# Expert stage of a decoder layer in float32: rows stationary and two experts in two column tiles, fixed expert order, six experts' weights resident

## The chip, the cores and the metric

The kernel runs on one core of one Trainium2 chip. The time is the device time of the program in microseconds (us), the median of the runs. The core has TensorE (PE, matmuls; PEld is its weight load), VectorE (DVE), ScalarE (ACT), GpSimd (POOL), SyncE (SP) and 16 DMA engines.

## What is computed

One decoder layer over 1024 prompt rows and 64 sample rows (T = 1088 rows of D = 1024): a gated delta rule mixer and a pooling mixer, cross-attention to 256 memory rows, and a mixture of experts. Everything is float32. The change touches the last part:

```python
def hier_moe(x, w_rg, w_re, w_gate, w_up, w_down):
    xf = x.reshape(T, D)
    g_sel = jnp.argmax(xf @ w_rg, axis=-1)                    # one group of 8
    e_logits = (xf @ w_re).reshape(T, 8, 8)                   # of the chosen group:
    top_v, top_i = lax.top_k(e_logits_of_group, 2)            # two of its 8 experts
    e_w = softmax(top_v) * group probability
    # rows of each expert are collected in blocks
    def block_fn(toks, e):
        xb = xf[toks]
        h = silu(xb @ w_gate[e]) * (xb @ w_up[e])             # 1024 -> 256
        return h @ w_down[e]                                  # 256 -> 1024
    # every row's two results are added, times their weights
```

64 experts have three matrices of 1 MiB (1.049 MB) each: 201.3 MB of weights. 2176 row assignments (2 x 1088) spread over 64 experts, 34 each on average.

## The kernel before

`build` runs six stages, each a block that all engines enter and leave together: `phase_a` and `phase_b` (projections, pooling, delta rule), `phase_c` (output projection, cross-attention, layer norms, router logits; it writes the rows `x2d` to DRAM), `phase_r` (routing), `phase_d` (experts), `phase_e` (weighted sum and the last layer norm).

`phase_r`: VectorE finds group and experts of each row by one-hot masks. TensorE counts how many earlier rows chose the same expert (two banks of ranks and a bank of totals). From the totals VectorE works out how many blocks of 64 rows each expert needs (L1875 to L1879), the first slot of each (`base`, L1880), and each row's slot (L1881 to L1886), then `M.dest` (L1887). GpSimd scatters the row numbers to `row_tok` in DRAM with 18 indirect DMAs (L1790). The list is read back, transposed on TensorE and kept as `idx_all`, one column for each block. A table `blk_d` in DRAM holds the expert of each block and the number of rounds. SyncE then reads this table and loads the weights of the first three blocks (`load_experts`, L1913 to L1917), the first right away, the others when the scatter is done.

`phase_d` is a loop of rounds with three blocks each (`RND` = 3), since the number of blocks depends on the routing. A block has 64 rows of one expert:

- GpSimd copies a column of `idx_all` (L1978) and gathers the block's rows from `x2d` into `xg` (L1980).
- TensorE `turn`: eight 64x128 transposes (L1995, L1997) to PSUM; ScalarE copies them to `xT` (L2045).
- TensorE `hidden` (L2008): the weights are stationary, 128x128 each, and the 64 rows move: 2 matrices x 2 column halves x 8 chunks = 32 matmuls with 64 moving columns.
- ScalarE tanh (L2049) and two VectorE steps (L2090, L2093) make the gated hidden values `hh`, with the hidden dimension on the partitions.
- TensorE `down` (L2019): 64 columns of `hh` are stationary, `wd` moves: 2 halves x 2 chunks = 4 matmuls with 512 moving columns, delayed by a block or two (`due`).
- ScalarE and VectorE copy a half each (L2054, L2081), and ScalarE's queue writes 64 rows to `y_rows` (L2058).
- SyncE refills the three weight slots: gate and up of slot j when `hidden` of the block before in that slot is done, `wd` when its `down` is done.

A float32 matmul of the source is two instructions on TensorE, a transpose is one. Each has a weight load.

`phase_e` gathers for each row its two results from `y_rows` by `M.dest` and adds, normalises and writes them.

Of the kernel before, what the change touches and what calls it, by code (L numbers as in the profile page):

```python
# [32 lines left out]
CW = 4  # L33
# [18 lines left out]
NBLK = (2 * T + E * (BLK - 1)) // BLK  # L52
RND = 3
NBLK = -(-NBLK // RND) * RND
LEAD = RND - 1
SLOTS = (LEAD + NBLK) * BLK
MIN_SLOTS = LEAD * BLK + 2 * T
FILL_ROWS = (SLOTS - MIN_SLOTS) // H
# [45 lines left out]
def routing_constants():  # L104
# [5 lines left out]
             row * np.arange(NBLK // RND) * RND, i[:, None]]  # L110
# [8 lines left out]
RC_ROUND = RC_START + NMAX  # L119
RC_PART = RC_ROUND + NBLK // RND  # L120
# [7 lines left out]
def phase_a(nc, A, O, M):  # L128

    with ExitStack() as ctx:  # L130
# [21 lines left out]
        prow = sb("prow", [R_ALL, P])  # L152
# [7 lines left out]
        pw_a = sb("pw_a", [P, 2, PM - 1 + SEQ])  # L160
        pw_as = sb("pw_as", [P, 2, NB, PM - 1 + DS])
# [459 lines left out]
def phase_b(nc, A, O, M):  # L621

    with ExitStack() as ctx:
# [56 lines left out]
        def _(sp):  # L680
# [6 lines left out]
            def body(h, zload, load):  # L687
# [23 lines left out]
                rows = M.y_rows[bass.ds(h * FILL_ROWS + MIN_SLOTS, FILL_ROWS), :].rearrange("(c p) d -> p c d", p=FILL_P)  # L711
# [1007 lines left out]
def phase_r(nc, A, O, M):  # L1719


    with ExitStack() as ctx:
# [12 lines left out]
        starts = rc[:, RC_START:RC_START + NMAX]  # L1735
        rounds = rc[:, RC_ROUND:RC_ROUND + NBLK // RND]
# [10 lines left out]
        big = sb("big", [P, E, NMAX])  # L1747
# [3 lines left out]
        one = sb("one", [P, E])  # L1751
        destf = sb("destf", [P, 2, NT])
        bexp = sb("bexp", [P, 1])
        bexpi = sb("bexpi", [P, 1], I32)
        npf = sb("npf", [P, NBLK // RND])
        npi = sb("npi", [P, 1], I32)
        zero = sb("zero", [BLK, LEAD + NBLK], I32)
        rowsf = sb("rowsf", [NBLK, BLK])
        rowsi = sb("rowsi", [NBLK, BLK], I32)
# [8 lines left out]
        @block.sync  # L1768
        def _(sp):
            sp.dma_start(rc[:, :], A["rconst"]).then_inc(rc_in, 16)  # L1770
            sp.dma_start(tok[:, :], A["tokens"]).then_inc(tok_in, 16)
            sp.wait_ge(zeroed, 1)
            sp.dma_start(M.row_tok.rearrange("(p n) o -> p (n o)", p=BLK), zero[:, :]).then_inc(table_zero, 16)
            sp.wait_ge(tab_ready, 1)
            sp.dma_start(M.blk_d[0:NBLK, :], bexpi[0:NBLK, :]).then_inc(tab_out, 16)
            sp.dma_start(M.blk_d[NBLK:NBLK + 1, :], npi[0:1, :]).then_inc(tab_out, 16)
# [18 lines left out]
        def _(act):  # L1795
# [5 lines left out]
            act.dma_start(rowsi[:, :], M.row_tok[LEAD * BLK:, :].rearrange("(b n) o -> b (n o)", n=BLK)).then_inc(rows_in, 16)  # L1801

        @block.tensor
        def _(pe):
# [10 lines left out]
            nc.tensor.transpose(bank[3][0:BLK, 0:NBLK], rowsf[:, :], M.ident[0:NBLK, 0:NBLK]).then_inc(from_pe, 1)  # L1815

        @block.vector
        def _(dve):
# [11 lines left out]
            def first_hot(out, x, best, iota, m, scratch, idx):  # L1830

                over = iota.unsqueeze(1).to_broadcast((P, NT, m))
                link(v.tensor_tensor(scratch, x, wide(best, m), ALU.is_equal))
                link(v.scalar_tensor_tensor(scratch, scratch, -float(m), over, ALU.mult, ALU.add))
                link(v.tensor_reduce(idx, scratch, AX_X, ALU.min))
                link(v.tensor_scalar(idx, idx, float(m), None, ALU.add))
                link(v.tensor_tensor(out, over, wide(idx, m), ALU.is_equal))
# [16 lines left out]
            first_hot(oh[:, 0], em[:, :, :], s1[2][:, :], iota64, E, e3[1][:, :, :], s1[1][:, :])  # L1854
            link(v.scalar_tensor_tensor(em[:, :, :], oh[:, 0], -2.0 * FAR, em[:, :, :], ALU.mult, ALU.add))
            link(v.tensor_reduce(s1[3][:, :], em[:, :, :], AX_X, ALU.max))
            first_hot(oh[:, 1], em[:, :, :], s1[3][:, :], iota64, E, e3[1][:, :, :], s1[1][:, :])
# [4 lines left out]
            for t in range(1, NT):  # L1862
# [12 lines left out]
            link(v.tensor_tensor(big[:, :, :], cnt[:, :].unsqueeze(2).to_broadcast((P, E, NMAX)),  # L1875
                                 starts.unsqueeze(1).to_broadcast((P, E, NMAX)), ALU.is_gt))
# [415 lines left out]
```

## Time and profile before

| | us |
|---|---|
| median of 3 runs | 3500.65 |
| lowest and highest run | 3489.74 and 3501.04 |
| span of the profiled execution (first to last instruction) | 3495.8 |
| expert stage, first gather to last output landed | 2517.5 to 3413 |
| last stage | 82 |

The time of the profiled execution is known by its span alone; the median of the runs is 4.85 us above it.

How to read the rows. A page of the profile gives the span. Stretches: after the bounds come the length, then for PE, PEld, DVE, ACT and POOL the busy us and the number of instructions in brackets, then TensorE's granted clock as a share of full speed (1.00 is 2.4 GHz, 0.50 is 1.2 GHz), the mean busy share of the 16 DMA engines, and GB/s moved. Timeline: start, duration, engine, line of the kernel, operation, output<-input, stationary tile, moving tile, count; in square brackets the idle time before it and what ended it. Instructions in a row are merged, so the pace of one is the time to the next row's start divided by the count. Waits: the waiting queue, the releaser, us in total, times, longest. An engine's queue is written SPq, ACTq. DMA issues: issuing engine, count, KB each, median us to landing. DMA queues: packets, MB, and the share of the 16 engines' time; q1 is SyncE's, q10 ScalarE's, q0 GpSimd's.

### The profile page before, as it was taken

What the parts mean: (1) busy time and instruction counts of PE and PEld (TensorE: products, weight loads), DVE (VectorE), ACT (ScalarE), POOL (GpSimd) and SP (SyncE); (2) the same over time, 40 slices, a digit from 0 to 9 for tenths busy, and PEclk for the clock granted to TensorE, in tenths of its full rate; (3) what the DMA queues carried; (4) which work ended last, traced back from release to release, by engine and by line L of the source; (5) the groups of instructions that cost most, each with busy time, mean ns of one, the idle gap of its engine ahead of it and who ended that gap; (6) DMA issues with size and microseconds to landing.
All of it is one profiled execution on the core that took longest, in us unless ns stands there. A gap on an engine that the chain in (4) does not pass through costs nothing. (4 is left out here: it accounts for less than half of the span.)

```text
span 3495.8 us, 38970 instructions
## 1 busy us (share of the span) xinstructions
PE 3112.4 (89%) x14930; PEld 2051.3 (59%) x14930; DVE 856.3 (24%) x1452; ACT 714.2 (20%) x1338; POOL 464.3 (13%) x465
## 2 busy tenths in 40 slices
PE   7999999999999999999679998888199999999990
PEld 6454456565656656575634455566077777777770
DVE  0011232525253443434222001211200110011016
ACT  2011121313222322313122112222011111111016
POOL 0000012111111212020213001110200000000005
PEclk7999999999999999999879998987589999999995
DMA  4201110202111020201051211022358777777756
GB/s 160 83 27 45 34 37 14 55 13 55 39 34 49 18 56 12 56 6 38 1 194 68 80 48 37 25 88 85 123 190 297 274 269 293 290 282 269 279 214 221
DMA packets 144620, 389.33 MB, mean 111 GB/s; under 512 B 13273, under 2 KB 81738, under 8 KB 119185
## 3 DMA queue, kind: packets, MB, share of 16 engines
q1 hardware_dynamic: 130115, 342.32, 28.1%
q0 software_dynamic: 8320, 26.23, 2.5%
q10 hardware_dynamic: 6126, 19.95, 1.5%
q8 instruction: 42, 0.69, 0.1%
q14 instruction: 17, 0.14, 0.0%
HBM read 332.73 MB, written 55.97 MB: 111 GB/s over the span
## 5 line engine op out<-in xcount | busy, mean ns | idle before, releaser
L745 PE MATMUL b_ring<-xT,win 128*128 128x512 f32 (+1 forms) x1920 | 684.4, 497 | 14.3 <-DMA win<-in_w_in 7.5
L745 PEld LDWEIGHTS b_ring<-xT,win 128*128 128x128 f32 x1920 | 309.0, 196 | 221.0 <-issue 199.8
L2008 PEld LDWEIGHTS d_h<-xT_e,wg_e 128*128 128x128 f32 x2112 | 253.8, 196 | 53.5 <-issue 53.5
L2019 PE MATMUL d_y<-wd_e,hh 128*64 128x512 f32 x544 | 280.2, 664 | 0.0
L2008 PE MATMUL d_h<-xT_e,wg_e 128*128 128x64 f32 x2112 | 262.9, 283 | 0.0
L2008 PE MATMUL d_h<-xT_e,wu_e 128*128 128x64 f32 x2112 | 259.5, 281 | 0.0
L2008 PEld LDWEIGHTS d_h<-xT_e,wu_e 128*128 128x128 f32 x2112 | 253.9, 196 | 0.0
L1077 POOL TENSOR_TENSOR off<-ea_a,const 128x512 f32<-128x512 f32 (+1 forms) x136 | 147.8, 1099 | 156.8 <-PE b_bank L827 123.7
L2019 PEld LDWEIGHTS d_y<-wd_e,hh 128*64 128x64 f32 x544 | 76.3, 150 | 149.6 <-issue 144.9
L836 PEld LDWEIGHTS b_bank<-Zs,X 128*128 128x128 f32 (+1 forms) x800 | 100.9, 194 | 73.8 <-issue 62.2
L1401 PE MATMUL c_bank<-w,mT 128*128 128x512 f32 (+1 forms) x288 | 127.5, 602 | 17.0 <-DMA w<-in_w_out 17.0
L1171 DVE TENSOR_TENSOR XT<-XT,b_bank 128x512 f32<-128x512 f32 (+1 forms) x112 | 69.4, 620 | 280.9 <-PE b_bank L836 280.9
L2090 DVE SCALAR_TENSOR_TENSOR th<-th,d_h 128x128 f32<-128x128 f32 x66 | 19.0, 288 | 480.2 <-ACT th L2049 480.2
L997 ACT COPY Zs<-b_bank 128x512 f32<-128x512 f32 (+1 forms) x112 | 59.6, 532 | 368.7 <-PE b_bank L827 368.7
L1401 PE MATMUL c_bank<-w,oTt 128*128 128x512 f32 (+1 forms) x288 | 127.6, 602 | 1.6 <-ACT oTt L1606 1.3
L1444 PE MATMUL c_bank<-xT,w 128*128 128x512 f32 (+1 forms) x384 | 126.3, 492 | 3.0 <-ACT kT L1572 2.2
L2081 DVE COPY yb<-d_y 64x512 f32<-64x512 f32 x68 | 46.4, 682 | 328.8 <-PE d_y L2019 328.8
L836 PE MATMUL b_bank<-Zs,X 128*128 128x128 f32 (+1 forms) x800 | 118.3, 289 | 8.7 <-ACT Zs L997 8.7
L336 PE MATMUL a_bank<-xT,wp 128*128 128x512 f32 (+1 forms) x384 | 124.8, 486 | 0.0
L336 PE MATMUL a_bank<-xT,wg 128*128 128x512 f32 (+1 forms) x384 | 124.6, 486 | 0.0
L827 PE MATMUL b_bank<-XT,off 128*128 128x128 f32 (+1 forms) x800 | 120.2, 292 | 2.6 <-DVE XT L1166 1.7
L1651 POOL TENSOR_TENSOR xo<-r,lng 128x1024 f32<-128x1024 f32 (+1 forms) x18 | 42.3, 2347 | 595.2 <-DVE r L1687 424.3
(368 smaller groups left out, 3806.0 us busy)
## 6 DMA issues: line engine op xcount, KB each, us to landing
wg_e<-in_w_gate SPq DMA_DIRECT2D x66, 1024.0 KB, 8.1
wu_e<-in_w_up SPq DMA_DIRECT2D x66, 1024.0 KB, 10.1
wd_e<-in_w_down SPq DMA_DIRECT2D x66, 1024.0 KB, 5.7
win<-in_w_in SPq DMA_DIRECT2D x40, 512.0 KB, 3.7
y_rows<-yb ACTq DMA_DIRECT2D x68, 256.0 KB, 7.1
y_rows<-const SPq DMA_DIRECT2D x8, 2080.0 KB
x_rows<-xo SPq DMA_DIRECT2D x16, 512.0 KB, 2.9
w<-in_cache_mem_k SPq DMA_DIRECT2D x8, 1024.0 KB, 7.0
```

The source lines that it names most:

```text
L336: mm = nc.tensor.matmul(b[:, 0:n], w[:, k, c * P:(c + 1) * P], M.xT[:, k, at:at + n], start=(k == 0), stop=(k == KC - 1))
L745: m = mm(ring[pos % 2][:, 0:n], win[:, f, k, :], M.xT[:, k, at:at + n], start=(k == 0), stop=(k == KC - 1))
L827: m = mm(b2[:, c * P:c * P + n], off[0:n, lev % 2, c, :], rhs, start=True, stop=True)
L836: m = mm(b3[:, c * P:c * P + n], X[0:n, c, :], Zs[0:n, c, 0:n], start=True, stop=True)
L997: a.copy(Zs[0:n, 0:nch, 0:n], grid(b2)).then_inc(ac_s, 1)
L1077: g_.tensor_tensor(off[0:n, lev % 2, 0:nch, 0:n], Am[0:n, 0:nch, 0:n], cols(M.level[:, lev, :]), ALU.mult).then_inc(pl_s, 1)
L1171: v.tensor_tensor(XT[0:n, 0:nch, 0:n], XT[0:n, 0:nch, 0:n], grid(b3), ALU.subtract).then_inc(dv_s, 1)
L1401: m = mm(bank[2 * (i % 2) + half][0:n, :], lhs(k), w[:, k, half * 512:(half + 1) * 512], start=(k == 0), stop=(k == KC - 1))
L1444: m = mm(bank[6 + u % 2][:, 0:n], w1[:, k, c * P:(c + 1) * P], M.xT[:, k, at:at + n], start=(k == 0), stop=(k == KC - 1))
L2008: m = mm(bH[:, (2 * a + c) * BLK:(2 * a + c + 1) * BLK], wv[:, k, c, :], xT[:, j, k, :], start=(k == 0), stop=(k == KC - 1))
L2019: m = mm(bY[s][0:BLK, half, :], hh[:, s, c, :], wd[:, s, c, half * 512:(half + 1) * 512], start=(c == 0), stop=(c == 1))
L2081: return v.tensor_copy(yb[:, s, 512:], bY[s][0:BLK, 1, :])
```

## The change

Routing. Slots are laid out by pairs of experts: 32 columns of 128 slots, of which expert 2i has the first 64 and expert 2i+1 the last 64. Rows past the 64th of an expert go to overflow blocks behind these (`MORE` = 34 columns at most). So only overflow needs a table in DRAM (`more_d`); its count is at least 1. VectorE's slot arithmetic is longer. SyncE loads pair 0 before the routing is known, and pairs 1 and 2 after the scatter. GpSimd clears and scatters as before, and the list of row numbers has 66 columns of 128.

Expert stage. 32 pairs in a fixed order, written out (no loop), with a ring of three pairs of weights. Now the rows are stationary (64 columns) and the weights move with 512 columns (gate and up side by side). The two experts of a pair use the two halves of the array's columns, and their matmuls alternate. The hidden values come out with rows on the partitions, so they are transposed by two more transposes before the down projection. Each step handles 128 partitions. Then a loop over the overflow blocks runs, each in series with 64 rows. SBUF room comes from freeing `xT` and `mT` before the expert stage and from letting `prow` share `pw_a` in `phase_a`.

The diff, cut to its core:

```diff
-RND = 3
-NBLK = -(-NBLK // RND) * RND
-LEAD = RND - 1
-SLOTS = (LEAD + NBLK) * BLK
+PAIRS = E // 2
+RING = 3
+MORE = 2 * T // BLK
+COLS = PAIRS + MORE
+SLOTS = COLS * P
...
@@ phase_r
-            sp.wait_ge(tab_out, 32)
-            load_experts(nc, sp, A, M, 0, lambda j: sp.wait_ge(scat, 16 * 2 * NT) if j == 1 else None)
+            load_pair(sp, A, M, 0)
+            sp.wait_ge(tab_ready, 1)
...
+            sp.wait_ge(scat, 16 * 2 * NT)
+            for i in range(1, RING):
+                load_pair(sp, A, M, i)
+            sp.wait_ge(tab_out, 32)
...
-            link(v.tensor_scalar(base[:, :], base[:, :], float(BLK), float(LEAD * BLK), ALU.mult, ALU.add))
-            v.tensor_tensor(em[:, 0:8, :], bank[0][:, :].rearrange("p (t e) -> p t e", e=E),
-                            base[:, :].unsqueeze(1).to_broadcast((P, 8, E)), ALU.add)
-            link(v.tensor_tensor(em[:, 8, :], bank[1][:, 0:E], base[:, :], ALU.add))
             for i in range(2):
-                link(v.tensor_tensor(e3[i][:, :, :], em[:, :, :], oh[:, i], ALU.mult))
-                link(v.tensor_reduce(destf[:, i, :], e3[i][:, :, :], AX_X, ALU.add))
+                v.tensor_tensor(e3[0][:, 0:8, :], bank[0][:, :].rearrange("p (t e) -> p t e", e=E), oh[:, i, 0:8], ALU.mult)
+                link(v.tensor_tensor(e3[0][:, 8, :], bank[1][:, 0:E], oh[:, i, 8], ALU.mult))
+                link(v.tensor_reduce(rank[:, i, :], e3[0][:, :, :], AX_X, ALU.add))
+                link(v.tensor_tensor(e3[1][:, :, :], base[:, :].unsqueeze(1).to_broadcast((P, NT, E)), oh[:, i], ALU.mult))
+                link(v.tensor_reduce(obase[:, i, :], e3[1][:, :, :], AX_X, ALU.add))
...
+            link(v.tensor_tensor(past[:, :, :], flat_rank.unsqueeze(2).to_broadcast((P, 2 * NT, NMAX - 1)),
+                                 starts.unsqueeze(1).to_broadcast((P, 2 * NT, NMAX - 1)), ALU.is_ge))
+            link(v.tensor_reduce(over[:, :, :].rearrange("p i t -> p (i t)"), past[:, :, :], AX_X, ALU.add))
...
+def load_pair(sp, A, M, i):
+    j = i % RING
+    for s in range(2):
+        e = 2 * i + s
+        sp.dma_start(M.wgu[:, j, s, 0], A["w_gate"][0, e].rearrange("(p k) f -> p k f", p=P)).then_inc(M.gu_in[j], 16)
+        sp.dma_start(M.wgu[:, j, s, 1], A["w_up"][0, e].rearrange("(p k) f -> p k f", p=P)).then_inc(M.gu_in[j], 16)
+    for s in range(2):
+        e = 2 * i + s
+        sp.dma_start(M.wd[:, j, s], A["w_down"][0, e].rearrange("(p c) d -> p c d", p=P)).then_inc(M.wd_in[j], 16)
...
@@ phase_d, SyncE
+            for i in range(RING, PAIRS):
+                j = i % RING
+                sp.wait_ge(hidden_s, i - RING + 1)
...
+                sp.wait_ge(downed, i - RING + 1)
...
@@ phase_d, GpSimd
+            for i in range(PAIRS):
+                if i >= 3:
+                    pool.wait_ge(turned, i - 2)
+                nc.gpsimd.indirect_dma_start(out=xg[:, i % 3, :], out_offset=None, in_=M.x2d,
+                                             in_offset=bass.IndirectOffsetOnAxis(ap=M.idx_all[:, i:i + 1], axis=0)
+                                             ).then_inc(xg_in[i % 3], 16)
...
@@ phase_d, TensorE
+            def hidden(i):
+                j = i % RING
+                pe.wait_ge(M.gu_in[j], 64 * (i // RING + 1))
+                pe.wait_ge(xt_set, i + 1)
+                if i:
+                    pe.wait_ge(silu_s, i)
+                for k in range(KC):
+                    for s in range(2):
+                        m = mm(bG[BLK * s:BLK * (s + 1), :], xT[:, i % 2, k, BLK * s:BLK * (s + 1)], M.wgu[:, j, s, :, k, :],
+                               start=(k == 0), stop=(k == KC - 1))
+                m.then_inc(hidden_s, 1)
...
+            def down(i):
+                j = i % RING
+                pe.wait_ge(M.wd_in[j], 32 * (i // RING + 1))
+                pe.wait_ge(ht_set, i + 1)
...
                 for half in range(2):
                     for c in range(2):
-                        m = mm(bY[s][0:BLK, half, :], hh[:, s, c, :], wd[:, s, c, half * 512:(half + 1) * 512],
+                        for s in range(2):
+                            m = mm(bY[half][BLK * s:BLK * (s + 1), :], hT[:, i % 2, c, BLK * s:BLK * (s + 1)],
+                                   M.wd[:, j, s, c, half * 512:(half + 1) * 512], start=(c == 0), stop=(c == 1))
+                m.then_inc(downed, 1)
+
+            turn(0)
+            for i in range(PAIRS):
+                hidden(i)
+                if i + 1 < PAIRS:
+                    turn(i + 1)
+                if i:
+                    down(i - 1)
+                turn_hidden(i)
+            down(PAIRS - 1)
...
+            with pe.Fori(0, more(pe)) as o:
+                pe.wait_ge(o_x_in, 16 * o + 16)
...
@@ phase_d, ScalarE
+            x(0)
+            for i in range(PAIRS):
+                tanh(i)
+                if i + 1 < PAIRS:
+                    x(i + 1)
+                if i:
+                    y(i - 1)
+                h_turn(i)
+            y(PAIRS - 1)
...
```

## Rows read from the trace of the kernel before

**Rows 1.** The page's head and part 6.

```profile
span 3495.8 us, 38970 instructions
...
wg_e<-in_w_gate SPq DMA_DIRECT2D x66, 1024.0 KB, 8.1
```

**Rows 2.** Stretches: us, busy by engine (instructions), clock, DMA share, GB/s.

```profile
2450.00:2500.00 50.00, 7.56 (x28) 5.09 (x28) 25.01 (x62) 1.19 (x5) 10.67 (x12) 0.53 0.06 10
2560.00:3380.00 820.00, 820.00 (x5081) 629.40 (x5081) 78.48 (x188) 90.40 (x188) 67.23 (x122) 0.96 0.76 277
```

**Rows 3.** Waits of SyncE's queue from 2560 to 3380 us.

```profile
SPq L1917 <- PE d_y L2019: 535.2, 62, 19.6
```

**Rows 4.** Timeline of TensorE, one block: start, duration, line, shape, count.

```profile
3381.65 3.98 PE L2008 MATMUL d_h<-xT_e,wg_e 128*128 128x64 f32 x32
...
3389.33 0.69 PE L1995 MATMUL d_t<-const,xg 64*128 64x64 f32 x2
...
3390.71 3.65 PE L2019 MATMUL d_y<-wd_e,hh 128*64 128x512 f32 x8
...
3394.28 0.33 PE L2008 MATMUL d_h<-xT_e,wg_e 128*128 128x64 f32 x1
```

**Rows 5.** Stretches in which DMA is saturated, columns as in rows 2.

```profile
2512.00:2517.00 5.00, 0.37 (x1) 0.13 (x1) 0.52 (x2) 0.00 (x0) 0.18 (x1) 0.50 0.98 410
2527.00:2532.00 5.00, 0.00 (x0) 0.00 (x0) 0.00 (x0) 0.00 (x0) 0.00 (x0) 0.50 1.01 281
3003.00:3023.00 20.00, 20.00 (x137) 16.58 (x137) 1.83 (x5) 2.31 (x5) 1.31 (x4) 1.00 1.02 386
```

**Rows 6.** DMA queues from 2560 to 3380 us: packets, MB, share.

```profile
q1 hardware_dynamic: 26784, 195.05, 63.6%
q0 software_dynamic: 4880, 15.99, 7.0%
q10 hardware_dynamic: 5013, 16.41, 5.0%
```

**Rows 7.** Timeline of all engines around the routing stage.

```profile
2454.11 0.46 SPq L1773 DMA_DIRECT2D row_tok<-zero  x1
...
2481.12 0.20 DVE L1880 TENSOR_SCALAR base<-base 128x64 f32<-128x64 f32 x1
...
2483.79 0.76 DVE L1885 TENSOR_TENSOR e<-em,oh 128x576 f32<-128x576 f32 x1
...
2510.15 0.57 ACTq L1801 DMA_DIRECT2D rowsi<-row_tok  x1
...
2512.82 0.42 SPq L1917 DMA_DIRECT2D wd_e<-in_w_down  x1
...
2517.49 0.94 POOL L1980 DMA_INDIRECT xg<-x_rows,idx  x1 [0.53 <-POOL idx L1978]
...
2535.51 0.55 PEld L1995 LDWEIGHTS d_t<-const,xg 64*128 64x128 f32 x2 [23.35 <-issue]
```

**Rows 8.** Timeline at the end of the expert stage.

```profile
3409.08 0.58 ACT L2054 COPY yb<-d_y 64x512 f32<-64x512 f32 x1 [2.77 <-PE d_y L2019]
...
3412.91 0.19 ACT L2071 COPY th<-th 1x1 f32<-1x1 f32 x1 [2.03 <-DMA y_rows<-yb]
```

**Rows 9.** Timeline of TensorE around an idle time, then the stretch after it.

```profile
1714.50 2.04 PE L827 MATMUL b_bank<-const,off 128*128 128x128 f32 x8 [7.25 <-POOL off L1077]
...
1723.40 1.06 PE L827 MATMUL b_bank<-XT,off 128*128 128x128 f32 x8
...
1714.50:1717.40 2.90, 2.04 (x8) 1.76 (x9) 0.82 (x2) 0.00 (x0) 1.08 (x1) 0.50 0.00 0
```

**Rows 10.** Timeline row with 64 stationary columns, and two stretches of it.

```profile
2414.38 16.40 PE L1401 MATMUL c_bank<-w,oTt 128*64 128x512 f32 x32 [0.39 <-ACT oTt L1626]
...
2414.00:2418.00 4.00, 3.62 (x5) 1.16 (x6) 0.00 (x0) 0.21 (x1) 0.00 (x0) 0.50 0.02 4
2422.00:2431.00 9.00, 9.00 (x24) 2.90 (x23) 0.19 (x1) 0.00 (x0) 0.00 (x0) 1.00 0.00 0
```

More of the change, by code:

```diff
@@ L1952, in phase_d @@
[L1952 to L1961 removed]
+        bY = [ctx.enter_context(nc.psum_tensor(f"d_y{i}", [P, 512], F32)) for i in range(2)]
@@ L1986, in _ @@
             mm, tr = nc.tensor.matmul, nc.tensor.transpose
-            pe.sem_inc(pe_s, PE.start)
-            def turn(i, j):
-                pe.wait_ge(ac_s, AC(i, f"x{j - 1}") if j else AC.last(i, f"x{RND - 1}"))
-                pe.wait_ge(xg_in[j], (i + 1) * 16)
-                rows = xg[:, j, :].rearrange("n (p k) -> n k p", k=KC)
-                mm(bT[:, 0:BLK], rows[:, 0, :], M.ident[0:BLK, 0:BLK], start=True, stop=True)
-                for k in range(1, KC):
-                    m = tr(bT[:, k * BLK:(k + 1) * BLK], rows[:, k, :], M.ident[0:BLK, 0:BLK])
-                m.then_inc(pe_s, 1)
@@ L2017, in down @@
                 for half in range(2):
                     for c in range(2):
-                        m = mm(bY[s][0:BLK, half, :], hh[:, s, c, :], wd[:, s, c, half * 512:(half + 1) * 512],
-                               start=(c == 0), stop=(c == 1))
-                m.then_inc(done, 1)
-            pe.wait_ge(cleared, 1)
-            for s in range(1, RND):
-                pe.wait_ge(wd_in[s], 16)
-                pe.sem_inc(wd_in[s], 16)
-            n = rounds(pe)
-            with pe.Fori(0, n) as i:
-                for j in range(RND):
-                    turn(i, j)
-                    down(i, due(j), pe_s)
-                    hidden(i, j)
@@ L2073, in _ @@
+            act.wait_ge(o_out, n * 16 + 16)
+            a.copy(th[0:1, 0, 0:1], th[0:1, 0, 1:2])
         @block.vector
@@ new lines, in y @@
+            def y(i):
+                dve.wait_ge(downed, i + 1)
+                if i >= 2:
+                    dve.wait_ge(y_out[i % 2], 16 * (i // 2))
+                v.tensor_copy(yb[:, i % 2, 512:], bY[1][:, :]).then_inc(y_hi, 1)
+            for i in range(PAIRS):
+                silu(i)
+                if i:
+                    y(i - 1)
+            y(PAIRS - 1)
+            dve.sem_inc(o_link, 1)
+            dve.wait_ge(y_out[0], 16 * PAIRS // 2)
+            with dve.Fori(0, more(dve)) as o:
+                dve.wait_ge(o_act, 4 * o + 2)
+                v.scalar_tensor_tensor(th[0:BLK, 0, :], th[0:BLK, 0, :], 1.0, bG[0:BLK, 0:FF], ALU.add, ALU.mult
+                                       ).then_inc(o_link, 1)
+                dve.wait_ge(o_link, o + 2)
+                v.scalar_tensor_tensor(hh[0:BLK, 0, :], th[0:BLK, 0, :], 0.5, bG[0:BLK, FF:2 * FF], ALU.mult, ALU.mult
+                                       ).then_inc(o_dve, 1)
+                dve.wait_ge(o_pe, 4 * o + 8)
+                dve.wait_ge(o_out, 16 * o + 16)
+                v.tensor_copy(yb[0:BLK, 0, 512:], bY[1][0:BLK, :]).then_inc(o_dve, 1)
```

370 lines of the change are left out of this document (207 added, 163 removed).

## The prediction

> **What bounds the kernel now.** I read the page first for the span, then the table of stretches, because a share over 3495.8 us mixes stages [rows 1]. The expert stage lasts from the first gather at 2517.5 us to 3413 us. In its middle 820 us TensorE is busy for all 820 us while the DMA engines are busy for 0.76 of the time [rows 2], so TensorE ends every wait there. The routing stage before it uses TensorE little [rows 2]; the last stage after it is 82 us and is not touched. SyncE confirms the order: it waited 535.2 us for a down projection before it could refill a weight buffer [rows 3].
>
> One block of 64 rows on TensorE, read from the start of one block to the start of the next, is 3394.28 - 3381.65 = 12.63 us [rows 4]. It is 64 instructions of the hidden layer in 7.68 us (0.12 us each, each with a full 128x128 weight load in front), 9 instructions of transposes in 1.38 us (0.15 us each), and 8 instructions of the down projection in 3.57 us (0.45 us each, 512 moving columns). Every float32 matmul in the source is two instructions. 66 weight triples are loaded [rows 1], so 22 rounds of three ran and there are 64 to 66 blocks. Two blocks are 25.3 us.
>
> **The change, part by part.**
>
> TensorE, per pair of experts. Hidden layer: 8 chunks x 2 experts = 16 matmuls = 32 instructions with 512 moving columns. Down projection: 8 matmuls = 16 instructions. Transposes: 8 + 2 = 10. The duration for the first two is that of the down projection before, which has the same form (64 columns stationary, 512 moving): 0.45 us. If the two column tiles don't overlap, a pair costs 32 x 0.45 + 16 x 0.45 + 10 x 0.15 = 14.4 + 7.2 + 1.5 = 23.1 us. If they overlap fully, 7.2 + 3.6 + 1.5 = 12.3 us. No row of before shows two column tiles at work together, so these are the two ends. A cost below the full overlap is excluded, since each tile has its own columns to stream. I take the lower end, but the forecast doesn't need all of it: with the DMA floor of 19.0 us (below), the 21.6 us of matmuls must shrink to 17.5 us, a factor of 1.23.
>
> The Trainium skill speaks for the overlap: its page TensorEngine Tiling (Array Packing), "Key Properties", says that tiles operate independently and can load weights and multiply in parallel. The Trainium skill's page TensorE: Matmul & The Clock Gate, "Measured speedup vs the span model", has 2.38 times for three column tiles. By the same efficiency two tiles would give an estimate of 1.6 times and 15 us a pair. No run here shows it yet.
>
> DMA. The weights of the 64 experts are 64 x 3.146 MB = 201.3 MB, the same bytes as before but for the padding block. A pair moves 6.29 MB of weights, gathers 128 rows (0.52 MB) and writes 128 rows (0.52 MB), 7.34 MB. What the engines move when they are saturated is in three rows: 386 GB/s over 20 us in the steady state at a share of 1.02, 410 GB/s for weights alone, and 281 GB/s in 5 us behind three gathers [rows 5]. By the queues' shares over 820 us the same bytes cost more: 195.05 MB in 0.636 x 820 = 522 us (374 GB/s), gathers 15.99 MB in 57 us (279 GB/s), writes 16.41 MB in 41 us (400 GB/s) [rows 6]. I take 386 GB/s, since that 20 us stretch holds the same mix of weights, gathers and writes without a gap. Then a pair costs 7.34 / 0.386 = 19.0 us. That is above 12.3 us, so I expect the bound to move from TensorE to DMA.
>
> Does the ring keep DMA full? When the gate and up weights of pair i land, the SyncE queue already holds the down weights of i, all of i+1, and gate and up of i+2, since hidden(i-1) and down(i-2) are done by then. That is 12.6 MB, 33 us of work. So the queue does not run dry in the steady state, and buffers coming free (the 535 us of waits before) stop mattering.
>
> Start. Pair 0's six loads are issued while SyncE is idle after 2454 us, and DMA is at a share of 0.06 in that stretch [rows 2]; they cost nothing. The slot arithmetic on VectorE grows. Before, it has a scaling of 0.20 us, two adds (like one on 576 elements) and four operations on 576 elements at 0.79 us a step [rows 7]. After, the scaling and the adds are gone, there are eight operations on 576 elements, two on 288 (0.5 us each) and nine tiny ones at 0.2 us. The sum is about +5 us on the path to the scatter. The 18 scatters are the same. So the scatter ends at 2515 instead of 2510 us. SyncE then issues 12 loads at 0.45 us before it reaches the end of the routing stage, where it had 6. All engines wait for it, so the gathers start near 2525 us instead of 2517.5 us, and TensorE at about 2532 us (before 2535.5 us, when it waited for three weight sets) [rows 7]. DMA works from 2516 us on. What it still has to move until the last down weights land is 31 x 6.29 + 16.8 + 16.3 = 228.1 MB, at 386 GB/s 591 us: 3107 us. The pieces on GpSimd (no index copy, 32 gathers instead of 66), ScalarE and VectorE are a few us a pair each and lie under the 19 us; without that cover they would add about 3 us a pair.
>
> End. At 3107 us TensorE is in hidden(31), which began when its weights landed, 5 us before. Then come the rest of it, down(30), the transpose and down(31): about 12 us. The overflow loop runs once at least, alone and in series, and its weights (3.1 MB, 8 us) arrive meanwhile. It is 9 transposes 1.4, copies 1.2, 16 x 0.45 = 7.2 hidden, tanh and two VectorE steps 1.2, transposes and copy 1.1, down 3.6, and the copy and write-out that took 3409.08 to 3412.91 = 3.8 us plus a last 0.2 [rows 8]. That is 19.5 us, with 2 us for reading the count. With 3 us for a lowered clock in it, the stage ends near 3107 + 12 + 25 = 3144 us rather than 3413 us, 269 us earlier. A second overflow block, possible by the 64 to 66, would add 20 us.
>
> The clock. A bound by DMA leaves TensorE some 7 us of idle time in each pair. After 7.25 us of idle at 1706 us eight matmuls took 2.04 us in place of 1.06, at a granted clock of 0.50 (1.2 GHz), and it was back at 1.00 (2.4 GHz) from 1723.4 us on [rows 9]. So I expect each pair's first 5 to 8 us at half speed, 2.5 to 4 us more, 16 us in all, still under 19.0. A stream of 128x64 stationary tiles does raise the clock: it began at 0.50 at 2414 us and had 1.00 from 2422 us [rows 10]. The Trainium skill's page TensorE: Matmul & The Clock Gate, "HAM oscillation — how this bites in real kernels", warns that a wait for DMA in every pass makes every burst start throttled; rows 9 agree for one pass. By it alone the whole burst would be at half speed, which is rival 2.
>
> Sum: 3495.8 - 269 = 3227 us of span. The median of the runs lies 4.85 us above the profiled span before, so the predicted time is 3232 us.
>
> **The rivals.**
>
> 1. The column tiles don't overlap: a pair takes 23.1 us, more than the DMA floor, and TensorE stays the bound at full clock. 32 x 23.1 = 739 us from 2532 us, then 25 us of overflow: 3296 us, 117 us earlier than before, 3384 us as a median. For it: no row shows an overlap, and float32 takes two instructions on the same tile one after the other. Against it: the down projection keeps 0.45 us an instruction with a weight load before each, so loads do hide behind matmuls [rows 4], and the alternating order gives each tile time to be loaded. The change would then do half of what it says.
>
> 2. Overlap, but half clock throughout: (7.2 + 3.6 + 1.5) x 2 = 24.6 us a pair, 787 us from 2532 us, end at 3319 + 30 = 3349 us, 3437 us as a median. For it: idle time in each pair. Against it: at 24.6 us TensorE would have no idle time, and rows 10 show that such a stream raises the clock.
>
> 3. Slower: no overlap and half clock together, or a float32 matmul in a column tile that takes twice the time beside another. (21.6 + 1.5) x 2 = 46.2 us a pair, 1478 us, end near 4045 us, 4133 us as a median. It decides from (3413 - 25 - 2532) / 32 = 26.8 us a pair upward. Against it: the 0.45 us of the same form [rows 4].
>
> 4. DMA slower than 386 GB/s: by the queues' shares the stream is 522 + 60 + 41 = 623 us, 32 us more, 3264 us. At 410 GB/s it is 556 us, 3197 us. Both ends are part of the forecast's case.
>
> **How the numbers follow.** The forecast (overlap, DMA bound, 3197 to 3264 us) has 0.64, rival 1 has 0.22, rival 2 has 0.08, rival 3 has 0.04; the rest, 0.02, is a change near zero through something unseen. The range 3190 to 3390 us takes in the forecast's case and rival 1, and leaves 0.14 out. A measurement of this kernel can tell 0.3% (10 us) from no change; faster is 0.95, within 0.01, slower 0.04.
>
> **What would show it.** In the expert stage of the profile after: DMA share near 1.0 and 380 GB/s instead of 0.76 and 277; TensorE waiting for a weight load before each hidden layer; SyncE's wait for the down projection nearly gone; a granted clock between 0.6 and 0.9. The starts of matmuls to the two tiles lie 0.43 us apart in pairs if they overlap, so that 32 instructions take some 7 us at full clock; with 14 us and a busy TensorE rival 1 holds. The forecast is wrong if TensorE has no idle time at 1.00, if DMA saturates below 360 GB/s, or if the first pair starts far later than 2532 us.

## The result, and the profile after

The changed kernel takes 3185.56 us (median of 4 runs, 3178.89 to 3188.46) against 3496.02 us before (4 runs, 3489.74 to 3501.04): a ratio of 0.911, 95% interval 0.909 to 0.913. It is faster by 310 us where 264 were forecast (3496 - 3232), and it lies 4.4 us below the low end of the range. The profiled execution has a span of 3177.0 us.

Where the time went is read from two marks that both kernels have: SyncE's load of the routing constants, the start of the routing stage, and its load of the layer norm's gain, the end of the expert stage. Before they are at 2453.25 and 3413.73 us, 960.5 us apart; after they are at 2447.05 and 3095.51 us, 648.5 us apart. So 312 us come from these two stages. The stages ahead, whose operations on TensorE did not change, ended 6 us earlier in this execution; a second profile of the same kernel starts routing at 2454.50 us and takes 644.1 us, so those 6 us are scatter.

The page of the changed kernel (span, DMA share and GB/s in 40 slices of the span, and three DMA issues: issuing engine, count, KB each, us to landing):

```profile
span 3177.0 us, 29740 instructions
...
DMA  5201020110101010102010522010042499999966
GB/s 176 91 30 30 24 60 21 37 39 28 47 23 47 25 51 18 57 14 62 8 35 4 208 76 90 26 54 27 29 160 79 183 421 421 421 421 421 422 241 234
...
wgu_e<-in_w_gate SPq DMA_DIRECT2D x65, 1024.0 KB, 28.8
...
y_rows<-yb ACTq DMA_DIRECT2D x32, 512.0 KB, 7.9
```

A load of weights now lands 29 us after its issue instead of 8 [rows 1]: it is not slower, it queues behind the others. 65 loads mean 64 experts and one overflow block.

The middle of the expert stage of the changed kernel as a stretch, which answers to the second row of [rows 2], and its DMA queues, which answer to [rows 6]:

```profile
core 0: us, PE busy (x) PEld busy (x) DVE busy (x) ACT busy (x) POOL busy (x), PEclk, DMA share, GB/s
2560.00:3040.00 480.00, 374.41 (x1648) 135.66 (x1645) 43.77 (x86) 68.40 (x142) 24.36 (x26) 0.89 1.01 421
```

```profile
q1 hardware_dynamic: 23793, 173.25, 86.5%
q10 hardware_dynamic: 4144, 15.08, 7.7%
q0 software_dynamic: 3744, 13.63, 7.1%
```

DMA is busy for the whole stretch and moves 421 GB/s; TensorE works 374 of 480 us. The bound has changed hands as forecast. By queue, the weights come at 173.25 MB in 415 us = 417 GB/s (before 374), the gathers at 13.63 MB in 34 us = 400 GB/s (before 279). That second pair of numbers is the surprise.

The timeline of TensorE for two pairs of the changed kernel, which answers to [rows 4], and its only large wait from 2560 to 3040 us:

```profile
2807.51 9.51 PE L2039 MATMUL d_g<-wgu_e,xT_e 128*64 128x512 f32 x32 [7.54 <-DMA wgu_e<-in_w_up]
2816.94 1.17 PE L2028 MATMUL d_t<-const,xg 128*128 128x128 f32 x8
2818.03 3.65 PE L2062 MATMUL d_y<-wd_e,hT 128*64 128x512 f32 x16
2821.62 0.51 PE L2049 MATMUL d_h<-const,hh 128*128 128x128 f32 x2
2824.27 7.09 PE L2039 MATMUL d_g<-wgu_e,xT_e 128*64 128x512 f32 x32 [2.15 <-DMA wgu_e<-in_w_up]
```

```profile
PE d_g L2039 <- DMA wgu_e<-in_w_up: 105.5, 25, 7.6
```

32 instructions of 512 moving columns in 7.09 us are 0.22 us each, half of the 0.45 us of [rows 4]: two tiles work at once. 16 of the down projection take 3.59 us. After 7.54 us of idle time the same 32 take 9.51 us, after 2.15 us they take 7.09: the lowered clock costs 2.4 us here, and DMA hides it. The pairs alternate in this way: from 2598 to 3031 us the hidden layers start in turn 15.0 to 16.8 and 17.7 to 19.8 us apart, 17.4 us on average. Two stretches of the first row show the clock, at 0.50 and then at 1.00:

```profile
2807.60:2812.40 4.80, 4.80 (x12) 1.39 (x14) 0.00 (x0) 0.00 (x0) 0.00 (x0) 0.50 1.01 420
2812.60:2816.80 4.20, 4.20 (x22) 1.22 (x18) 0.00 (x0) 0.00 (x0) 0.00 (x0) 1.00 1.02 423
```

The tail of the changed kernel, the last pair's hidden layer, the overflow block's hidden layer and down projection, and the end of the stage:

```profile
3049.40 9.73 PE L2039 MATMUL d_g<-wgu_e,xT_e 128*64 128x512 f32 x32 [5.80 <-DMA wgu_e<-in_w_up]
...
3073.41 9.66 PE L2089 MATMUL d_g<-wgu_e,xT_e 128*64 128x512 f32 x16 [1.91 <-ACT xT_e L2154]
...
3085.34 5.34 PE L2099 MATMUL d_y<-wd_e,hT 128*64 128x512 f32 x8 [0.35 <-ACT hT L2159]
...
3094.69 0.19 ACT L2167 COPY th<-th 1x1 f32<-1x1 f32 x1 [3.31 <-DMA y_rows<-yb]
```

### The profile page after: what moved, and what is told of

Same layout as the page of the kernel before. It is cut to its first block and busy times, and to the rows that moved or that the text cites. A ratio compares the mean times of both kernels' runs of the same rounds, so it can differ in the third digit from the quotient of the medians.

```text
span 3177.0 us, 29740 instructions
## 1 busy us (share of the span) xinstructions
PE 2672.5 (84%) x11460; PEld 1541.0 (49%) x11460; DVE 826.2 (26%) x1363; ACT 695.7 (22%) x1301; POOL 422.0 (13%) x367
## 5 line engine op out<-in xcount | busy, mean ns | idle before, releaser
L2039 PE MATMUL d_g<-wgu_e,xT_e 128*64 128x512 f32 x1024 | 261.0, 669 | 113.1 <-DMA wgu_e<-in_w_up 111.3
L2039 PEld LDWEIGHTS d_g<-wgu_e,xT_e 128*64 128x64 f32 x1024 | 79.0, 154 | 272.9 <-issue 156.0
L2062 PE MATMUL d_y<-wd_e,hT 128*64 128x512 f32 x512 | 116.9, 599 | 1.3 <-ACT hT L2126 1.3
L2176 DVE SCALAR_TENSOR_TENSOR th<-th,d_g 128x256 f32<-128x256 f32 x32 | 13.5, 421 | 397.5 <-ACT th L2120 397.5
L825 PEld LDWEIGHTS b_bank<-XT,off 128*128 128x128 f32 (+1 forms) x800 | 100.1, 195 | 31.2 <-DVE XT L1164 10.5
L1058 POOL TENSOR_TENSOR ea_a<-ea_a,sch 128x512 f32<-128x512 f32 (+1 forms) x24 | 19.0, 790 | 686.1 <-ACT ea_a L986 686.1
L1399 PEld LDWEIGHTS c_bank<-w,mT 128*128 128x128 f32 (+1 forms) x288 | 53.6, 188 | 88.2 <-issue 68.6
L1442 PEld LDWEIGHTS c_bank<-xT,w 128*128 128x128 f32 x384 | 63.6, 193 | 65.2 <-issue 64.4
```

The source lines that it names most:

```text
L825: m = mm(b2[:, c * P:c * P + n], off[0:n, lev % 2, c, :], rhs, start=True, stop=True)
L1399: m = mm(bank[2 * (i % 2) + half][0:n, :], lhs(k), w[:, k, half * 512:(half + 1) * 512], start=(k == 0), stop=(k == KC - 1))
L1442: m = mm(bank[6 + u % 2][:, 0:n], w1[:, k, c * P:(c + 1) * P], M.xT[:, k, at:at + n], start=(k == 0), stop=(k == KC - 1))
L2039: m = mm(bG[BLK * s:BLK * (s + 1), :], xT[:, i % 2, k, BLK * s:BLK * (s + 1)], M.wgu[:, j, s, :, k, :], start=(k == 0), stop=(k == KC - 1))
L2062: m = mm(bY[half][BLK * s:BLK * (s + 1), :], hT[:, i % 2, c, BLK * s:BLK * (s + 1)], M.wd[:, j, s, c, half * 512:(half + 1) * 512], start= ...
```

## The experiments

Stage lengths below are between the two marks (start of routing, end of the expert stage); they leave the scatter of the stages ahead out. The changed kernel has 648.5 and 644.1 us, so a difference of about 4 us between single profiles says nothing. Where no number of runs is given, there was one.

### Do the two column tiles work at once, and what is it worth?

First, both experts in the first tile, with the same instructions otherwise:

```diff
-                        m = mm(bG[BLK * s:BLK * (s + 1), :], xT[:, i % 2, k, BLK * s:BLK * (s + 1)], M.wgu[:, j, s, :, k, :],
-                               start=(k == 0), stop=(k == KC - 1))
+                        m = mm(bG[0:BLK, :], xT[:, i % 2, k, BLK * s:BLK * (s + 1)], M.wgu[:, j, s, :, k, :],
+                               start=(k == 0 and s == 0), stop=(k == KC - 1 and s == 1))
...
-                            m = mm(bY[half][BLK * s:BLK * (s + 1), :], hT[:, i % 2, c, BLK * s:BLK * (s + 1)],
-                                   M.wd[:, j, s, c, half * 512:(half + 1) * 512], start=(c == 0), stop=(c == 1))
+                            m = mm(bY[half][0:BLK, :], hT[:, i % 2, c, BLK * s:BLK * (s + 1)],
+                                   M.wd[:, j, s, c, half * 512:(half + 1) * 512], start=(c == 0 and s == 0),
+                                   stop=(c == 1 and s == 1))
```

> The changed kernel with both experts of a pair computed in the first column tile: the same count of instructions, but all write to the first 64 partitions, where the second expert's result is added to the first's; the upper 64 partitions hold zeros, so the results of the layer are left out in that sense. Theory (the overlap of two tiles is what brings TensorE below the DMA time; this is the price of rival 1 of the prediction): 32 x 0.43 + 16 x 0.43 + about 1.9 of transposes and changes = 22.5 us a pair against 17.4 us, TensorE busy all the time at a clock near 1.00, 32 x 5.1 = 163 us and more are added, 3340 to 3380 us. Rival (two matmuls in one tile overlap as well, the tiles don't matter): 3177 to 3205 us.

Measured 3373.16 us. The timeline of TensorE in this kernel, one pair, and its stretch from 2560 to 2960 us:

```profile
2805.41 13.95 PE L2040 MATMUL d_g<-wgu_e,xT_e 128*64 128x512 f32 x32
2819.28 1.16 PE L2029 MATMUL d_t<-const,xg 128*128 128x128 f32 x8
2820.37 7.08 PE L2063 MATMUL d_y<-wd_e,hT 128*64 128x512 f32 x16
2827.39 0.50 PE L2050 MATMUL d_h<-const,hh 128*128 128x128 f32 x2
```

```profile
2560.00:2960.00 400.00, 400.00 (x1036) 137.29 (x1035) 26.91 (x53) 42.49 (x88) 16.85 (x18) 1.00 0.82 324
```

A pair takes 22.4 us (its 32 instructions 13.87 us, its 16 of the down projection 7.02), TensorE never idles, and DMA falls to 0.82. This is rival 1 of the prediction, made on purpose: it gave 3384 us there. Without the overlap the change would still have won 123 us (3496 - 3373); the overlap wins the other 188.

Second, the two tiles' matmuls one tile after the other instead of alternating:

```diff
-                for k in range(KC):
-                    for s in range(2):
+                for s in range(2):
+                    for k in range(KC):
...
-                    for c in range(2):
-                        for s in range(2):
+                    for s in range(2):
+                        for c in range(2):
```

> The changed kernel with the matmuls of the two column tiles one tile after the other instead of alternating; the same instructions and bytes. Theory (alternation is what makes two tiles work at once, and it hides TensorE below the DMA time): no overlap, 48 instructions of 0.43 us and the transposes make 22 to 23 us a pair against 17.4 us of DMA, so TensorE becomes the bound at a clock near 1.00: 32 x 5.3 = 170 us and more are added, 3350 to 3380 us. Rival (the engine finds the second tile's work by itself, or TensorE would not have been the bound anyway): unchanged, 3177 to 3190 us.

Measured 3203.39 us, neither of the two. The timeline of TensorE in this kernel, one pair, and the end of the last pair's hidden layer, where the down projection of the pair before follows directly:

```profile
2812.93 12.29 PE L2039 MATMUL d_g<-wgu_e,xT_e 128*64 128x512 f32 x32
2825.15 1.16 PE L2028 MATMUL d_t<-const,xg 128*128 128x128 f32 x8
2826.24 3.71 PE L2062 MATMUL d_y<-wd_e,hT 128*64 128x512 f32 x16
...
3084.04 0.64 PE L2062 MATMUL d_y<-wd_e,hT 128*64 128x512 f32 x1
3084.47 0.59 PE L2039 MATMUL d_g<-wgu_e,xT_e 128*64 128x512 f32 x1
3084.52 0.59 PE L2062 MATMUL d_y<-wd_e,hT 128*64 128x512 f32 x1
3084.89 0.59 PE L2039 MATMUL d_g<-wgu_e,xT_e 128*64 128x512 f32 x1
```

The hidden layer took 12.2 us, not 13.9, and the down projection (four instructions of one tile, then four of the other) still 3.6 us. The last lines show why: by the order of the program these are the first tile's matmuls of the down projection and the second tile's last ones of the hidden layer, and the former start before their turn, between the latter. The engine overlaps matmuls to different tiles where a tile changes, but only a few instructions deep. 13.9 - 12.2 = 1.7 us is the work of four instructions (0.43 us each). So a pair took 17.38 us, by chance the 17.4 us of DMA; TensorE never waited from 2560 to 3040 us, and DMA moved 414 GB/s, so TensorE was just the bound. My theory that only alternation gives overlap fell; the new one, a depth of about four, says what happens when the down projection's runs are eight long:

```diff
-                for half in range(2):
-                    for c in range(2):
-                        for s in range(2):
+                for s in range(2):
+                    for half in range(2):
+                        for c in range(2):
```

> As the run with the tiles one after the other, but now the down projection too takes all of its eight instructions of one tile before the eight of the other (there it had four and four). Theory (the engine starts a second tile's matmuls at most some four instructions ahead of their turn: there 32 instructions of the hidden layer took 12.3 us instead of 13.7, and four and four overlapped wholly at 3.6 us): the down projection takes 16 x 0.43 - 1.5 = 5.4 us, a pair 17.4 + 1.8 = 19.1 us, and the time is 32 x 1.7 = 55 us above that run, about 3255 us. Rival (the down projection overlaps in any order, because it is short): about 3203 us as there.

Measured 3262.37 us. TensorE's timeline in this kernel:

```profile
2806.10 12.29 PE L2039 MATMUL d_g<-wgu_e,xT_e 128*64 128x512 f32 x32
2818.32 1.16 PE L2028 MATMUL d_t<-const,xg 128*128 128x128 f32 x8
2819.41 5.42 PE L2062 MATMUL d_y<-wd_e,hT 128*64 128x512 f32 x16
```

16 instructions take 5.35 us (2824.76 - 2819.41), as the depth of four gives, and a pair 19.09 us. The time is 7 us above the 3255 expected.

### Why DMA moved 421 GB/s and not 386

The kernel before gathers 64 rows into partitions 0 to 63; the changed one gathers 128 rows into all partitions. Two experiments keep the changed kernel and gather 64 rows a pair, once into neighbouring partitions, once into every second one (the cuts leave out that the rest of the tile is set to zero):

```diff
-                nc.gpsimd.indirect_dma_start(out=xg[:, i % 3, :], out_offset=None, in_=M.x2d,
-                                             in_offset=bass.IndirectOffsetOnAxis(ap=M.idx_all[:, i:i + 1], axis=0)
+                nc.gpsimd.indirect_dma_start(out=xg[0:BLK, i % 3, :], out_offset=None, in_=M.x2d,
+                                             in_offset=bass.IndirectOffsetOnAxis(ap=M.idx_all[0:BLK, i:i + 1], axis=0)
```

> The changed kernel, but each gather brings only the 64 rows of the pair's first expert into partitions 0 to 63; the second expert's rows are left out and its half of the tile is zero. Theory (a gather into 64 neighbouring partitions slows all transfers, as the kernel before did at 277 GB/s for some 3.3 us a gather): a pair moves 7.08 MB but loses about 1.1 us, so 17.9 us a pair, about 395 GB/s in the expert stage and 3190 to 3200 us. Rival (386 GB/s before came from a shallow queue of weights, not from the gather): 421 GB/s, 16.8 us a pair, 20 us less, about 3160 us.

```diff
-                nc.gpsimd.indirect_dma_start(out=xg[0:BLK, i % 3, :], out_offset=None, in_=M.x2d,
+                nc.gpsimd.indirect_dma_start(out=xg[0:P:2, i % 3, :], out_offset=None, in_=M.x2d,
```

> As the run with 64 rows in partitions 0 to 63, but the 64 rows go to every second of the 128 partitions; the same count of rows and bytes; half of the computation's rows are left out again. If the place of the partitions is what slows (many transfers into a half of them): 421 GB/s and about 3160 us while the run with neighbouring partitions is near 395 GB/s. If the count of 64 rows in one gather is what slows: 395 GB/s and 3190 to 3200 us, as there. If neither slows (the shallow queue did it): both near 3160 us.

Measured 3190.26 us and 3163.05 us; the stages are 655.2 and 628.3 us long. The same rows, bytes and instructions, and 27 us between them, 0.84 us for each of 32 gathers. The data of a gather move about 4.5 to 7 us after its issue. Those 2.5 us for one gather each, first with neighbouring, then with every second partition (columns as in [rows 2]):

```profile
2812.50:2815.00 2.50, 0.00 (x0) 0.00 (x0) 0.00 (x0) 0.37 (x1) 0.00 (x0) 1.00 1.00 279
```

```profile
2816.30:2818.80 2.50, 2.50 (x12) 0.88 (x14) 0.00 (x0) 0.37 (x1) 0.00 (x0) 1.00 1.02 419
```

Over the gathers of some 400 us these stretches show 261 to 288 GB/s with neighbouring partitions (22 gathers, mean 274), 401 to 426 with every second (23, mean 417), and 405 to 424 in the changed kernel itself (23, mean 417). The DMA share is about 1.0 in all of them: the engines look equally busy and move a third less. Outside these stretches the first experiment also has 421 GB/s (2815 to 2825 us). The loss in a stretch, 2.5 us x (1 - 274 / 417) = 0.86 us, agrees with the 0.84 us a gather that the stage lost.

The changed kernel itself has one gather of the old shape, that of its overflow block, into partitions 0 to 63. It was issued at 3041.80 us, and these are the 2.5 us in which its data moved:

```profile
3046.00:3048.50 2.50, 0.00 (x0) 0.00 (x0) 0.00 (x0) 0.00 (x0) 0.00 (x0) 0.89 1.04 279
```

The reverse, in the kernel before: its gather widened to 128 partitions.

```diff
-        idx = sb("idx", [BLK, RND], I32)
-        xg = sb("xg", [BLK, RND, D])
+        idx = sb("idx", [P, RND], I32)
+        xg = sb("xg", [P, RND, D])
...
+            nc.gpsimd.memset(idx[:, :], 0).then_inc(idx_zero, 1)
+            pool.wait_ge(idx_zero, 1)
```

> The kernel before, with its gather widened from 64 rows in partitions 0 to 63 to 128 rows in 128 partitions (the second 64 indices are zero and their rows are not used): 0.26 MB more a block. Theory (the place of the gather in half of the partitions was what held the saturated rate at 386 GB/s and 281 GB/s behind three gathers): saturated stretches show 415 to 425 GB/s, also right after the first three gathers, in spite of more bytes; the time stays that of before, 3487 to 3503 us, since TensorE bounds it. Rival (something else in the kernel before, such as the loop, the run-time addresses of the weights or the short queue): saturated stretches stay near 386 GB/s.

Measured 3490.49 us beside 3499.53 us, no change that counts. One gather of this kernel, issued at 2808.57 us, in the same 2.5 us, then the saturated 18 us around it; then the kernel before after a gather issued at 2803.12 us:

```profile
2813.00:2815.50 2.50, 2.50 (x23) 2.50 (x23) 0.00 (x0) 0.00 (x0) 0.00 (x0) 1.00 1.04 433
2803.00:2821.00 18.00, 18.00 (x121) 14.80 (x121) 1.84 (x5) 2.30 (x5) 1.32 (x3) 1.00 1.01 422
```

```profile
2807.60:2810.10 2.50, 2.50 (x24) 2.50 (x23) 0.00 (x0) 0.00 (x0) 0.00 (x0) 1.00 1.05 285
```

These are the clearest examples. Of 25 such stretches of each kernel, those with a DMA share of 1.00 or more show 261 to 351 GB/s in the kernel before (11, mean 302) and 351 to 439 with the widened gather (8, mean 392). Behind the first three gathers the experiment has 431 and 406 GB/s (2515 to 2520 and 2520 to 2525 us), where [rows 5] have 281. Not all its stretches reach 422: one from 2840 to 2858 us has 387 at a share of 0.99. There the short queue of the kernel before may run empty in between, as the next section shows for a ring of two; that was not separated in this run.

For the 20 us of [rows 5] with 386 GB/s it can be. Three stretches inside them, the first two behind gathers issued at 2997.71 and 3010.34 us, the third between:

```profile
3003.00:3005.50 2.50, 2.50 (x23) 2.50 (x23) 0.00 (x0) 0.00 (x0) 0.00 (x0) 1.00 1.03 277
3014.00:3016.50 2.50, 2.50 (x24) 2.50 (x23) 0.00 (x0) 0.00 (x0) 0.00 (x0) 1.00 1.06 300
3007.00:3013.00 6.00, 6.00 (x27) 3.32 (x26) 0.57 (x2) 0.86 (x2) 1.10 (x2) 1.00 1.02 424
```

An estimate from these figures: 386 GB/s over 20 us are 7.72 MB, at 421 GB/s 18.3 us, and two gathers at 0.84 us each make up the rest. So the 386 GB/s was the rate of a mix with this gather; between the gathers the engines moved 424 GB/s.

The Trainium skill's page SBUF — State Buffer, section "Door 1: The DMA port swizzle", says that DMA bandwidth depends on how many of SBUF's 16 ports a transfer's partitions reach, and that partitions 0 to 63 reach only 8. The runs agree in the direction, and every second of 128 partitions is as fast as all of them. That the ports are the cause is what the Trainium skill's page says; the runs show the dependence on the partitions, and of neighbouring ones only 0 to 63 were tried. The Trainium skill's page gives 196 GB/s for such a transfer of 1 MiB alone; with weights beside it all queues together moved 274 GB/s here.

### Is the ring of three needed, and how near is TensorE?

A ring of two pairs, four experts resident:

```diff
-RING = 3
+RING = 2
```

> The changed kernel with a ring of two pairs of weights instead of three (four experts resident). Theory (the queue only has to hold more than TensorE takes between the landing of a pair and the freeing of its buffers; at a landing of gate and up the queue holds the pair's down weights and the next gate and up, 6.3 MB or 15 us, against 8 to 13 us until the next are issued): DMA stays at 1.00 and 421 GB/s, 3177 to 3195 us. Rival (six resident experts are needed to keep DMA full, as the deep queue of the change suggests): DMA share under 0.95 and more than 20 us slower, above 3200 us.

Measured 3226.36 us, 41 us above the change: my theory fell. The stretch from 2560 to 2960 us of this kernel, and two pieces of one pair:

```profile
2560.00:2960.00 400.00, 286.85 (x1252) 103.49 (x1248) 33.75 (x66) 53.17 (x110) 20.66 (x22) 0.86 0.99 396
```

```profile
2813.00:2829.00 16.00, 12.61 (x48) 4.45 (x50) 0.84 (x2) 1.83 (x4) 0.94 (x1) 0.79 1.02 418
2829.00:2833.00 4.00, 2.53 (x12) 0.75 (x8) 0.69 (x1) 0.96 (x2) 0.00 (x0) 1.00 0.93 335
```

When gate and up had landed (TensorE began at 2816.39 us), 6.3 MB or 15 us were left in the queue. The next loads were issued at 2831.13 us, 14.7 us later, after a hidden layer at lowered clock (10.03 us), the transposes and the down projection. The few tenths of margin did not suffice, and the queue runs dry for a moment, the second stretch with 335 GB/s: at 396 GB/s a pair of 7.34 MB takes 18.5 us instead of 17.4. That the start of a transfer uses up the margin is my reading; no run separates it. I had counted the hidden layer and the down projection at 8 to 13 us. A share of 0.99 hides such a gap; GB/s shows it.

How far TensorE stands behind is seen without the down weights' loads after the third pair:

```diff
-                sp.wait_ge(downed, i - RING + 1)
-                for s in range(2):
-                    e = 2 * i + s
-                    sp.dma_start(M.wd[:, j, s], A["w_down"][0, e].rearrange("(p c) d -> p c d", p=P)
-                                 ).then_inc(M.wd_in[j], 16)
...
-                pe.wait_ge(M.wd_in[j], 32 * (i // RING + 1))
+                pe.wait_ge(M.wd_in[j], 32)
```

> The changed kernel without the loads of the down weights from pair 3 on (the three resident sets are used again, so the result is left out). A pair moves 5.24 MB. Theory (the stage is bound by DMA at 421 GB/s and TensorE at full clock needs 12.2 us a pair, close behind): 12.5 us a pair, 32 x 4.9 = about 150 us less, 3020 to 3040 us, and TensorE nearly always busy at a clock above 0.95. Rival (TensorE's clock falls in every pair in spite of that, as rule and gaps say, and TensorE takes over at 15 us a pair or more): about 3100 us.

Measured 3045.59 us, 6 us above the range expected: I had counted 32 pairs without these loads, and there are 29 (29 x 5.0 = 144 us, not 150). Its stretch from 2560 to 2800 us:

```profile
2560.00:2800.00 240.00, 239.01 (x1145) 89.74 (x1143) 30.68 (x60) 48.32 (x100) 18.78 (x20) 1.00 1.02 421
```

5.24 MB a pair at 421 GB/s are 12.4 us, and TensorE needs about the same: both are full, the clock stays at 1.00, and a pair takes 12.43 us, of which TensorE waits 0.2 us for weights. In the changed kernel TensorE thus has 5 us of slack a pair, part of which the lowered clock uses.

### The start of the stream

Pair 0 loaded after the scatter too, and all three pairs loaded before the routing is known:

```diff
-            load_pair(sp, A, M, 0)
...
-            for i in range(1, RING):
+            for i in range(RING):
```

> The changed kernel with pair 0's weights also loaded only after the scatter. Theory (the stage is a stream of bytes from the first load on): 6.29 MB more in it, at 421 GB/s 15 us more from the start of the routing stage to the end of the expert stage than the changed kernel's 648 us, 3192 to 3205 us. Rival (the gathers and not the weights set the start, as they land after them): under 5 us more.

```diff
-            load_pair(sp, A, M, 0)
+            for i in range(RING):
+                load_pair(sp, A, M, i)
...
-            for i in range(1, RING):
-                load_pair(sp, A, M, i)
```

> The changed kernel with the weights of pairs 1 and 2 also loaded before the routing is known, instead of after the scatter. Theory (the expert stage is nothing but a stream of bytes at 421 GB/s once it starts): 12.6 MB move into an idle stretch, 30 us less, about 3156 us. Rival (the scatters or the small transfers of the routing stage suffer from the loads, and the stage starts later by what is won, or the first gather and not the stream sets the start): 3175 to 3190 us.

The late one took 3198.98 us, a stage of 662.7 us: 14 to 19 us more than the change, as 6.29 MB at 421 GB/s say. The early one took 3171.27 us (4 runs), a stage of 633.1 us: 11 to 15 us less, half of the 30 expected. I ran it again beside the change itself:

> The version that loads all three resident pairs before the routing is known, once more beside the changed kernel on the same chip. The first look gave 3171 us, 14 us under the change and not the 30 us of a pure stream of bytes: all buffers are full at 2505 us and DMA is idle (share 0.03 from 2510 to 2520 us) until hidden(0) frees the first at 2539 us. Theory: 10 to 18 us less than the changed kernel again. Rival (the gain was scatter of the stages ahead): within 5 us.

> The changed kernel itself once more, as the measure for the version that loads all three pairs early. 3178 to 3190 us.

The early version took 3172.85 us (5 runs, ratio to before 0.908, 0.907 to 0.909), the change 3182.29 us (5 runs, 0.911, 0.910 to 0.912): 9.4 us less, just under the 10 I had expected at least, with intervals that do not meet. It is the fastest version here that computes the whole layer. Three stretches of it tell where the rest went:

```profile
2500.00:2510.00 10.00, 0.00 (x0) 0.00 (x0) 0.00 (x0) 0.00 (x0) 7.66 (x8) 0.50 0.56 226
2510.00:2520.00 10.00, 0.00 (x0) 0.00 (x0) 0.00 (x0) 0.00 (x0) 5.64 (x6) 0.50 0.03 4
2520.00:2530.00 10.00, 2.41 (x11) 1.84 (x12) 0.45 (x2) 1.07 (x2) 3.81 (x4) 0.50 0.49 158
```

All three buffers are full at about 2505 us, and DMA has only the gathers until hidden(0) frees the first buffer at 2539.6 us. A stream can start early only as far as buffers reach.

## Why the prediction was wrong

The time fell below the range through one term of the sum, the rate of DMA. Smaller steps missed too. Point by point:

- TensorE a pair, 12.3 us at full overlap: 12.2 us measured (7.0 + 1.1 + 3.6 + 0.5). The lower of the two ends was the right one to take; no row of before shows two tiles at work, so by the rows this was a choice between two values that came out well. The estimate of 1.6 times for two tiles was too low: 13.87 us against 7.0 is a factor of 2.0. The needed factor of 1.23 was worked out for 19.0 us of DMA; for 17.4 us it is about 1.32, which the run with tiles in turn just reached (matmuls of 15.9 us instead of 20.9, a pair of 17.38 us).
- DMA, "I take 386 GB/s": this is the step that failed. It measured 421 GB/s, so a pair took 17.4 us and not 19.0. 228.1 MB then take 542 us and not 591, 49 us less (227.6 MB were moved from 2510 to 3052 us, at 420 GB/s); the miss of the whole is 46 us. The 386 GB/s was a true row, but of a mix with a gather into 64 partitions, and the change replaces this gather by one into 128. I had read the gathers' 279 GB/s [rows 6] and the 281 GB/s behind three of them [rows 5] as what a gather costs, and did not ask what in its shape made them slow or whether the change keeps it. A second slip set the low end: 410 GB/s came from 5 us of weights alone, at a share of 0.98, and was taken for a ceiling. So the last rival let DMA be much slower than 386 but hardly faster.
- Start: VectorE +5 us (constants to the last slot operation 37.0 us, before 32.1), first gather at 71.7 us after the constants against 64.2 before, +7.5 as worked out; TensorE began 81.0 us after the constants (2528.0 us), where 78.8 were forecast (2532 us with the stage starting at 2453.25).
- The ring keeps DMA full: right. 33 us of work in the queue were argued, and a load lands 29 us after its issue. That SyncE's wait for the down projection would be nearly gone was wrong: it waited 173.5 us of the 480 from 2560 to 3040 us (535.2 of 820 before), but with a full queue behind it, so that this wait cost nothing.
- The clock: 2.5 to 4 us a pair were forecast, 1.4 to 2.9 us were measured in the pairs after 5.5 to 7.6 us of idle time, none in those after 2.2 us or less; the mean clock is 0.89. Rival 2, the half clock throughout, did not come: the hidden layer that starts at 2807.51 us has a granted clock of 0.50 for its first 5 us and of 1.00 after them, and every second pair stays at 1.00. The Trainium skill's page TensorE: Matmul & The Clock Gate, section "HAM oscillation — how this bites in real kernels", says that a wait for DMA can make every burst of matmuls start throttled; the trace agrees for the pair after the long wait and not for the one after the short. From such a start the prediction went on to a whole burst at half speed; the trace does not bear that step out.
- End: from the last weights (3052 us by 2510 + 542) to the end of the stage 43 us, forecast 37. The clock in the tail cost more than the 3 us set for it, some 7: the overflow block's hidden layer took 9.66 us instead of 7.2, the last pair's 9.73, the down projection 5.34 instead of 3.6. One overflow block ran.
- The sum: 3144 - 49 (rate) + 6 (tail) - 6 (scatter of the stages ahead) = 3095 us, the measured end of the stage. The median of the runs lies 8.6 us above the profiled span and not 4.85, since the profiled execution was the fastest of the four: 3177.0 + 8.6 = 3185.6 us.
- Rival 1 at 3384 us was 3373 us when made; nothing measured speaks for rival 3.

## What to carry to other kernels

When a change moves the bound to DMA, the rate of the old kernel is only good for the old shapes: look for the transfers that make its saturated stretches slow, and ask whether the change keeps them. Here a gather into partitions 0 to 63 slowed what ran beside it, without any sign in the busy share; spread over all 128 or over every second one it did not. Two half-width float32 matmul streams in two column tiles ran at twice the rate of one when their instructions alternated or changed tile every four instructions.

## What the runs showed of the hardware

- Two column tiles of 64 overlap fully in float32: 32 instructions with 512 moving columns in 7.0 us at full clock, against 13.9 in one tile.
- Matmuls to the other tile start ahead of their turn by some four instructions: runs of four overlap wholly (3.6 us for 16), runs of eight in part (5.35 us), runs of sixteen hardly (12.2 us for 32).
- 421 GB/s was sustained for 480 us, with weights, gathers and writes mixed.
- A gather of 64 rows into neighbouring partitions lowered the rate of everything to 274 GB/s (from 417) for some 2.5 us; the same gather into every second partition did not.
